# One turn of the modulation per feed-forward stage, in a kernel of two transformer blocks on one core

## The chip, the core and the metric

The kernel runs on one core of one Trainium2 chip. The core has TensorE (matmuls; in the profile PE for the matmuls and PEld for the loads of their weights), VectorE (DVE), ScalarE (ACT), GpSimd (POOL) and SyncE (SP), which issues nearly all transfers here. The engines run their own queues in order and wait for each other on semaphores. The metric is the device time of one execution in microseconds; a time given for a kernel is the median of its runs.

## What is computed

The reference is two transformer blocks of two layers each, at 256 tokens of 1024 channels in float32. The first block has four feed-forward parts, each a SwiGLU that is added to x with a factor of 0.5, with a mixer between:

```python
def swiglu(x, w_gate, w_up, w_down):          # 1024 -> 2752 -> 1024
    return (jax.nn.silu(x @ w_gate) * (x @ w_up)) @ w_down

# first block, per layer
x = x + 0.5 * swiglu(rms_norm(x, g[0]), ...)
x = x + mix
x = x + 0.5 * swiglu(rms_norm(x, g[2]), ...)
```

The second block needs, per layer, a modulation: six vectors of 1024 for the tokens and six for a context, which depend on nothing but its inputs c and c_ctx:

```python
sh1, sc1, g1, sh2, sc2, g2 = split_mod(silu(c)     @ w_mod[i] + b_mod[i])   # w_mod[i]: 1024 x 6144
ch1, cc1, cg1, ch2, cc2, cg2 = split_mod(silu(c_ctx) @ w_mod[i] + b_mod[i])
```

Since the products with `w_mod` don't depend on x, the kernel makes them beside the first block's work. The two halves of 6144 columns are cut into 24 groups of 512 columns. Twenty groups are made in the four feed-forward stages, five in each, and four in a mixer, in another way.

## The kernel before

**A feed-forward stage** is one call of `swiglu` (from L703). It loops over 22 steps f of 128 hidden channels. Each step has three weight tiles of 128x1024 (gate, up, down; 512 KB each), fetched by SP (`fetch`, L242) into a ring of four slots. For accuracy each tile is split into a high and a low part: ScalarE writes the high one (`split_hi`, L250), VectorE the low one (`split_lo`, L256). TensorE takes a tile in `three` with eight pairs of matmuls on the high part (L267, L268) and eight on the low part (L271), which wait for VectorE's split. `rise(f)` takes the gate and up tiles; VectorE scales the result (L858), ScalarE applies SiLU (L824), VectorE multiplies and splits the product (L863, L866, L868); `fall(f - 1)` adds the down tile of the step before into banks 0 to 3 of PSUM, which `open_banks` (L223, one matmul with zeros per bank) has cleared at the head of the stage. The last `fall(21)` goes by pairs of chunks (`three_by_pairs`, L310 to L314) after its tile's split is done, and VectorE adds the sums to x (`settle`, L846).

**The modulation in the stage.** Group g's weights (four transfers of 512 KB, L749) land in one of two places. TensorE makes the group after step f = 4, 8, 12, 16 and 20 (`modulate`, L785): for each of eight chunks c of 128 channels a matmul whose weights are 32 columns, of which the first two are c and c_ctx and the others zero, and which runs over 512 columns of `w_mod`. Chunk c goes to the 32 partitions from 32 * (c % 4) of bank 6, so four column groups work side by side; the first four matmuls start the bank, the last four add to it. In the profile each has two records, 16 to a group. One step later, at f = 5, 9, 13, 17 and 21, the group is turned: ScalarE copies bank 6 to SBUF (L829), TensorE sums the four strips and turns rows into partitions with four matmuls against `side`, a table of 128x2 (`turn`, L794, eight records, result in bank 7), and VectorE adds the bias and stores 4x2 columns in `mods` (L876). These stand on the queues like this:

- TensorE at step f: `rise(f)`, `fall(f - 1)`, the turn if one is due, the modulation's matmuls if a group is due.
- ScalarE: two splits, SiLU, the copy (which waits for the group's matmuls), the split of the next up tile.
- VectorE: splits and products, the split of the next up tile, then the add, which waits for the turn. At f = 21 there is no next up tile; the split of the last down tile stands behind the add.

The weights with the zeros lie where the inputs of `lam` (256 columns) were: `c_wide` gives eight blocks of 32 columns, filled once in `prepare`.

Of the kernel before, what the change touches and what calls it, by code (L numbers as in the profile page):

```python
# [21 lines left out]
ALU = mybir.AluOpType  # L22
AX = mybir.AxisListType.X

P = 128
D = 1024
KD = D // P
T = 256
FF = 2752
FT = -(-FF // P)  # L30
HD = 64
# [10 lines left out]
RING = 4  # L42
# [7 lines left out]
for _name, _n in (  # L50
    ("norm_g", 6 * KD), ("conv_w", CC * CONV_W), ("conv_b", CC), ("ln_g", CC), ("ln_b", CC),
    ("ev_q_g", 1), ("ev_k_g", 1), ("od_q_g", 1), ("od_k_g", 1), ("pool_scale", CC),
    ("b_mod", 2 * 6 * KD), ("norm1", 2 * KD), ("norm2", 2 * KD), ("subln", 1), ("final", KD),
    ("c", KD * 2), ("ev_sink", 8), ("swa_sink", 16), ("lam", 4 * HD),
):
    VEC[_name] = (sum(n for _, n in VEC.values()), _n)
VECS = sum(n for _, n in VEC.values())

CON = {}
for _name, _n in (("ident", P), ("rot", P), ("iota", P), ("cos", T), ("sin", T), ("side", 2), ("row_pick", 30), ("rows_pick", 30)):  # L60
    CON[_name] = (sum(n for _, n in CON.values()), _n)
CONS = sum(n for _, n in CON.values())

# [1 line left out]
def _constants():  # L65

    i = np.arange(P)
    con = np.zeros((P, CONS), np.float32)

    def put(name, a):  # L70
        o, n = CON[name]
        con[:, o:o + n] = a

    put("ident", np.eye(P))

    rot = np.zeros((P, P))
    for m in range(P):
        q = m % 32
        rot[m + 16 if q < 16 else m - 16, m] = -1.0 if q < 16 else 1.0
    put("rot", rot)  # L80
    put("iota", np.broadcast_to(i, (P, P)))
    put("side", i[:, None] % 32 == np.arange(2))
    column = np.arange(30)
    put("row_pick", i[:, None] // HD == column - 14)
    put("rows_pick", np.broadcast_to((column == 14) | (column == 15), (P, 30)))
    t = np.arange(T)
    inv = (np.float32(10000.0) ** (-np.arange(0, 32, 2, dtype=np.float32) / np.float32(32))).astype(np.float32)
    ar = (t // 64).astype(np.float32)[:, None] * inv
    ac = (t % 64).astype(np.float32)[:, None] * inv
    ang = np.concatenate([ar, ar, ac, ac], axis=-1)  # L90
    put("cos", np.concatenate([np.cos(ang).T] * 2))
    put("sin", np.concatenate([np.sin(ang).T] * 2))
    q, s = t[:, None], t[None, :]
    dist = q - s

    def mask(valid):
        return np.where(valid, 0.0, NEG)

    branches = [(dist >= 0) & (dist <= w) & (dist % d == 0) for w, d in ((128, 1), (512, 4), (2048, 16))]
    many = sum(b.astype(np.float32) for b in branches)  # L100
    start = np.clip(t % 64 - 8, 0, 48)
    near = (s % 64 >= start[:, None]) & (s % 64 < start[:, None] + 16)
    masks = np.stack([
        mask((dist >= 0) & (dist <= 127)), np.where(many > 0, np.log(np.maximum(many, 1)) / SCALE, NEG), mask(near),
        mask(np.abs(dist) <= 128),
    ]).astype(np.float32)
    masks = masks.reshape(4, 2, P, T).transpose(0, 2, 1, 3)
    count = np.stack([1.0 / np.minimum(t + 1, w).astype(np.float32) for w in POOLS]).astype(np.float32)
    return con, np.ascontiguousarray(masks).reshape(4, P, 2 * T), np.ascontiguousarray(
        np.broadcast_to(count, (P, CC, T)))  # L110
# [29 lines left out]
class Core:  # L140
# [59 lines left out]
    def c_wide(self):  # L200


        return self.v("lam").rearrange("p (c m) -> p c m", m=32)

    def region(self, first, *shape):

# [496 lines left out]
def swiglu(k, a, n, groups, part, gain, ahead):  # L703
# [10 lines left out]
    silu, hid, both, parts, h = k.region(0, 2, T), k.region(2 * T, 2, T), k.region(4 * T, 2, 2, T), k.hid, k.parts[part]  # L714
    inverse = inverse_norm(k).unsqueeze(1).to_broadcast([P, 2, T])
    acc = k.ps[:, 0:4].rearrange("p b (c t) -> p (b c) t", t=T)
    c_wide = k.c_wide()
    mods, bias = k.mods[:].rearrange("p l n m -> p (l n) m"), k.v("b_mod")
    mod_w = [k.region(8192 + s * RING * D, RING, D) for s in range(2)]
    assert L < FT - 1  # L720

    def gate_at(f):

# [10 lines left out]
    def group_made(f):  # L734

        return f // RING - 1 if f and f % RING == 0 and f // RING <= G else None

    def group_kept(f):

        return group_made(f - 1) if f else None  # L740

    with nc.Block() as block:
        @block.sync
# [15 lines left out]
        @block.tensor  # L759
        def _(pe):  # L760
            def rise(f):

                pe.wait_ge(scaled.sem, scaled.after(f - 1))
                for m, j in enumerate((gate_at(f), up_at(f))):
                    out = k.ps[:, 4 + f % 2, m * T:(m + 1) * T]
                    k.three(pe, j, 0, [(out, q, h[:, 0, q], h[:, 1, q]) for q in range(KD)],
                            True).then_inc(done.sem, 1)

            def fall(f):

                pe.wait_ge(ready.sem, ready.after(f + 1))
                j, odd = down_at(f), f % 2
                terms = [(acc[:, q], q, parts[:, odd, 0], parts[:, odd, 1]) for q in range(KD)]
                if f < FT - 1:
                    k.three(pe, j, 0, terms, False).then_inc(done.sem, 1)
                else:
                    k.three_by_pairs(pe, j, terms, summed, done)

            def modulate(g):

                pe.wait_ge(copied.sem, copied.after(g))
                pe.wait_ge(landed[g % 2].sem, landed[g % 2].after(16 * RING * (g // 2 + 1)))
                for c in range(KD):
                    q, r, m = c % 4, c // 2, c % 2
                    last = nc.tensor.matmul(k.ps[32 * q:32 * q + 32, 6], c_wide[:, c],  # L785
                                            mod_w[g % 2][:, r, m * RING * P:(m + 1) * RING * P], start=c < 4, stop=c >= 4)
                last.then_inc(modded.sem, 1)

            def turn(g):

                pe.wait_ge(copied.sem, copied.after(g + 1))
                pe.wait_ge(taken.sem, taken.after(g))
                for r in range(RING):
                    last = nc.tensor.matmul(k.ps[:, 7, 2 * r:2 * r + 2], k.scratch[:, r * P:(r + 1) * P],  # L794
                                            k.c("side"), start=True, stop=True)
                last.then_inc(turned.sem, 1)

            k.open_banks(range(4))
            for f in range(FT):
                rise(f)  # L800
                if f:
                    fall(f - 1)
                if group_kept(f) is not None:
                    turn(group_kept(f))
                if group_made(f) is not None:
                    modulate(group_made(f))
            fall(FT - 1)
            if gain is not None:
                pe.wait_ge(taken.sem, taken.after(G))
                for c in range(KD):  # L810
                    sum_squares(k, pe, c)

        @block.scalar
        def _(act):
            k.split_hi(act, up_at(0))
            root_of_inverse(k, act)
            for f in range(FT):
# [4 lines left out]
                act.wait_ge(scaled.sem, scaled.after(f + 1))  # L822
                act.wait_ge(hidden.sem, hidden.after(f - 1))
                nc.scalar.activation(silu[:, f % 2], both[:, f % 2, 0], ACT.Silu).then_inc(silus.sem, 1)  # L824
                g = group_kept(f)
                if g is not None:
                    act.wait_ge(modded.sem, modded.after(g + 1))
                    act.wait_ge(turned.sem, turned.after(g))
                    nc.scalar.activation(k.scratch[:, 0:RING * P], k.ps[:, 6], ACT.Copy).then_inc(copied.sem, 1)  # L829
                if f < FT - 1:  # L830
                    k.split_hi(act, up_at(f + 1))
# [10 lines left out]
        def _(dve):  # L842
# [9 lines left out]
            for f in range(FT):  # L852
# [16 lines left out]
                                        ALU.subtract).then_inc(ready.sem, 1)  # L869
                if f < FT - 1:  # L870
                    k.split_lo(dve, up_at(f + 1))
                g = group_kept(f)
                if g is not None:
                    at = groups[g] * RING
                    dve.wait_ge(turned.sem, turned.after(g + 1))
                    nc.vector.tensor_tensor(mods[:, at:at + RING], k.ps[:, 7, 0:2 * RING].rearrange("p (r m) -> p r m", m=2),  # L876
                                            bias[:, at:at + RING].unsqueeze(2).to_broadcast([P, RING, 2]),
                                            ALU.add).then_inc(taken.sem, 1)
            k.split_lo(dve, down_at(FT - 1))
            settle(0)  # L880
            settle(1)
# [5 lines left out]
                    settle(m + 2)  # L887
    for s in (scaled, silus, hidden, rounded, ready):
        s.ends(FT)
    for s in (modded, copied, turned, taken):  # L890
        s.ends(G)
    for m in range(2):
        landed[m].ends(16 * RING * ((G + 1 - m) // 2))
    summed.ends(KD // 2)
# [920 lines left out]
def prepare(k):  # L1815
# [4 lines left out]
    with nc.Block() as block:  # L1820
        @block.vector
        def _(dve):
# [9 lines left out]
            dve.wait_ge(lam.sem, lam.after(1))  # L1832
            nc.vector.tensor_scalar(k.lam[:, 7:8], k.lam[:, 4:5], -LAM_INIT, None, ALU.add)
            dve.wait_ge(copied.sem, copied.after(2))
            nc.vector.tensor_copy(k.c_wide()[:, :, 0:2], k.v("c").rearrange("p (c m) -> p c m", m=2))

        @block.scalar
        def _(act):
# [192 lines left out]
def _paired(a, heads, shared):  # L2031

    a = a.reshape(heads // shared // 2, 2, shared, -1)
    return a.transpose(0, 2, 1, 3).reshape(heads, -1)
# [12 lines left out]
def layouts(i):  # L2047

    out = {"x": _chunks(i["x"][0]), "ctx": _chunks(i["ctx_2"][0])}
    for name in ("gate", "up"):  # L2050
# [15 lines left out]
        "norm1": _columns(i["norm1_g_2"]), "norm2": _columns(i["norm2_g_2"]),  # L2066
        "subln": _columns(i["diff_subln_g_2"]), "final": _columns(i["final_g_2"]),
        "c": np.stack([_columns(i["c_2"]), _columns(i["c_ctx_2"])], axis=-1).reshape(P, -1),
        "ev_sink": rows(_paired(i["ev_sinks"], 8, 4)), "swa_sink": rows(_paired(i["swa_sink_2"], 16, 4)), "lam": rows(i["diff_lambda_2"]),
    }  # L2070
    out["vec"] = np.concatenate([vec[n] for n in VEC], axis=1)
    out["con"], out["masks"], out["counts"] = _constants()
# [49 lines left out]
```

## Time and profile before

| | us |
|---|---|
| three runs | 4441.82, 4443.00, 4447.25 |
| median | 4443.0 |
| the profiled execution, its own time | 4443.73 |
| its span, first to last instruction | 4442.0 |

Mean granted clock of TensorE over the span: 0.966 of full speed. Stage by stage the feed-forward parts take about 22 to 237, 423 to 637, 637 to 850 and 990 to 1199 us of the span.

In the rows below times are microseconds from the span's start. "x8" is the number of instructions merged in a row. What stands in brackets at the end of a timeline row is how long the engine was idle ahead of it and what ended that: `[1.48 <-DVE ring_lo L256]` is 1.48 us until VectorE's L256 wrote ring_lo. "issue" is idle time in which the engine waited for nothing that the profile shows. PEclk is the clock that TensorE was granted, as a share of full speed (1.00 is 2.4 GHz, 0.50 is 1.2 GHz).

### The profile page before, as it was taken

What the parts mean: (1) busy time and instruction counts of PE and PEld (TensorE: products, weight loads), DVE (VectorE), ACT (ScalarE), POOL (GpSimd) and SP (SyncE); (2) the same over time, 40 slices, a digit from 0 to 9 for tenths busy, and PEclk for the clock granted to TensorE, in tenths of its full rate; (3) what the DMA queues carried; (4) which work ended last, traced back from release to release, by engine and by line L of the source; (5) the groups of instructions that cost most, each with busy time, mean ns of one, the idle gap of its engine ahead of it and who ended that gap; (6) DMA issues with size and microseconds to landing.
All of it is one profiled execution on the core that took longest, in us unless ns stands there. A gap on an engine that the chain in (4) does not pass through costs nothing. (4 is left out here: it accounts for less than half of the span.)

```text
span 4442.0 us, 80986 instructions
## 1 busy us (share of the span) xinstructions
PE 4140.8 (93%) x30112; PEld 3783.9 (85%) x30112; DVE 3035.1 (68%) x5253; ACT 1803.5 (41%) x2654; POOL 37.9 (1%) x54
## 2 busy tenths in 40 slices
PE   8988999989888789999999899999996899999998
PEld 8956999959884589899888898998886699899887
DVE  5575565646523538887888588878884559887887
ACT  4324343333322434444333444443333444444333
POOL 0000000000000001000000010000000001000000
PEclk9988999989999999999999999999998999999999
DMA  6643666526430037655777476557772157556775
GB/s 228 211 140 103 225 201 226 185 79 230 150 104 19 29 119 228 184 177 177 235 234 233 148 229 181 176 182 235 233 235 66 58 172 228 166 174 199 236 234 183
DMA packets 299942, 783.42 MB, mean 176 GB/s; under 512 B 32800, under 2 KB 133152, under 8 KB 298912
## 3 DMA queue, kind: packets, MB, share of 16 engines
q1 hardware_dynamic: 299680, 779.77, 56.5%
q8 instruction: 183, 3.00, 0.3%
q14 instruction: 79, 0.65, 0.0%
HBM read 728.26 MB, written 51.38 MB: 176 GB/s over the span
## 5 line engine op out<-in xcount | busy, mean ns | idle before, releaser
L250 ACT ACTIVATE ring_hi<-ring 128x1024 fp32r<-128x1024 f32 x1163 | 1232.8, 1061 | 1927.5 <-PE banks L271 1239.5
L256 DVE TENSOR_TENSOR ring_lo<-ring,ring_hi 128x1024 fp32r<-128x1024 f32 x1163 | 1424.2, 1226 | 698.7 <-ACT ring_hi L250 686.5
L267 PE MATMUL banks<-h_parts,ring_hi 128*128 128x256 f32 x4824 | 1221.3, 290 | 86.8 <-ACT ring_hi L250 85.5
L268 PE MATMUL banks<-h_parts,ring_hi 128*128 128x256 f32 x4824 | 1198.3, 285 | 0.0
L267 PEld LDWEIGHTS banks<-h_parts,ring_hi 128*128 128x128 f32 x4824 | 936.9, 194 | 101.6 <-issue 52.1
L268 PEld LDWEIGHTS banks<-h_parts,ring_hi 128*128 128x128 f32 x4824 | 938.2, 194 | 0.3
L282 PE MATMUL banks<-h_parts,ring_hi 128*128 128x512 f32 x3048 | 763.5, 392 | 0.1
L271 PE MATMUL banks<-h_parts,ring_lo 128*128 128x256 f32 x4824 | 682.0, 284 | 0.9 <-DVE ring_lo L256 0.6
L282 PEld LDWEIGHTS banks<-h_parts,ring_hi 128*128 128x128 f32 x3048 | 548.2, 189 | 99.5 <-issue 1.5
L271 PEld LDWEIGHTS banks<-h_parts,ring_lo 128*128 128x128 f32 x4824 | 627.3, 193 | 2.5 <-DVE ring_lo L256 2.5
L285 PEld LDWEIGHTS banks<-h_parts,ring_lo 128*128 128x128 f32 x3048 | 415.8, 190 | 29.7
L285 PE MATMUL banks<-h_parts,ring_lo 128*128 128x256 f32 x3048 | 425.0, 282 | 0.0
L1691 DVE TENSOR_TENSOR scratch<-con,picks 128x1024 f32<-128x1024 f32 x192 | 235.2, 1225 | 128.1 <-PE banks L1573 128.1
L267 PE MATMUL banks<-h_parts_ctx,ring_hi 128*128 128x256 f32 x912 | 225.5, 285 | 0.0
L268 PE MATMUL banks<-h_parts_ctx,ring_hi 128*128 128x256 f32 x912 | 223.5, 283 | 0.0
L1573 PE MATMUL banks<-scratch 128*128 128x128 f32 x1536 | 202.6, 275 | 0.0
L1573 PEld LDWEIGHTS banks<-scratch 128*128 128x128 f32 x1536 | 187.9, 192 | 0.0
L267 PEld LDWEIGHTS banks<-h_parts_ctx,ring_hi 128*128 128x128 f32 x912 | 174.8, 192 | 8.6 <-issue 8.4
L268 PEld LDWEIGHTS banks<-h_parts_ctx,ring_hi 128*128 128x128 f32 x912 | 174.7, 192 | 0.1
L1702 DVE TENSOR_TENSOR scratch<-scratch,big 128x256 f32<-128x256 f32 x384 | 161.0, 419 | 19.9 <-DMA scratch<-act_store 19.1
L1707 DVE TENSOR_TENSOR h_parts<-scratch,h_parts 128x256 fp32r<-128x256 f32 x384 | 164.2, 428 | 13.1
L268 PE MATMUL banks<-hidden_parts,ring_hi 128*128 128x256 f32 x672 | 165.0, 284 | 0.0
(213 smaller groups left out, 3732.6 us busy)
## 6 DMA issues: line engine op xcount, KB each, us to landing
ring<-peer_u_dram SPq DMA_DIRECT2D x384, 512.0 KB, 4.1
ring<-peer_v_dram SPq DMA_DIRECT2D x384, 512.0 KB, 3.7
act_store<-acts_out SPq DMA_DIRECT2D x384, 128.0 KB, 3.2
scratch<-act_store SPq DMA_DIRECT2D x384, 128.0 KB, 3.5
ring<-ffn_gate_dram SPq DMA_DIRECT2D x88, 512.0 KB, 3.7
ring<-ffn_up_dram SPq DMA_DIRECT2D x88, 512.0 KB, 3.6
ring<-ffn_down_dram SPq DMA_DIRECT2D x88, 512.0 KB, 3.6
big<-mod_w_dram SPq DMA_DIRECT2D x80, 512.0 KB, 4.6
```

The lines of the kernel that those rows point to most:

```text
L250: self.nc.scalar.activation(self.hi[:, n % 2], self.ring[:, self.slot(j)], ACT.Copy).then_inc(self.count("tile_hi").sem, 1)
L256: self.nc.vector.tensor_tensor(self.lo[:, self.slot(j)], self.ring[:, self.slot(j)], self.hi[:, n % 2].bitcast(F32), ALU.subtract).then_in ...
L267: self.nc.tensor.matmul(out, w, b_hi, start=opens and m == 0, stop=False)
L268: self.nc.tensor.matmul(out, w, b_lo, start=False, stop=False)
L271: ins = self.nc.tensor.matmul(out, self.lo[:, self.slot(j), c * P:(c + 1) * P], b_hi, start=False, stop=opens and m == last)
L282: self.nc.tensor.matmul(out, self.hi[:, j % 2, c * P:(c + 1) * P], b_both, start=False, stop=False)
L285: ins = self.nc.tensor.matmul(out[:, 0:T], self.lo[:, self.slot(j), c * P:(c + 1) * P], b_hi, start=False, stop=False)
L1573: last = nc.tensor.matmul(k.ps[:, n % R, t * P:(t + 1) * P], marks[:, n % 2, 0, t], marks[:, n % 2, 1, t], start=True, stop=True)
L1691: nc.vector.tensor_tensor(marks[:, n % 2], iota, k.picks[:, 0:2, at].unsqueeze(3).to_broadcast([P, 2, B, NKEYS]), ALU.is_equal).then_inc(m ...
L1702: nc.vector.tensor_tensor(hid[:, r % 2], act_in[:, r % R], G[:, e], ALU.mult).then_inc(weighted.sem, 1)
L1707: nc.vector.tensor_tensor(h[:, 1, r % 2], hid[:, r % 2], h[:, 0, r % 2].bitcast(F32), ALU.subtract).then_inc(ready.sem, 1)
```

## The change

The five groups of a stage now gather in bank 6, each in two rows of its own in every strip, and are turned once, at step 21.

- c and c_ctx move from columns 0 and 1 to columns 8 and 9 of each block of 32. For group g the matmul's weights are the 32 columns from 8 - 2g, so that the two columns land in rows 2g and 2g + 1 and the other rows get zeros. Eight columns of zeros (`after_lam`) follow, since the last block's window reaches past its end.
- Every modulation matmul adds to the bank (start=False); `open_banks` opens bank 6 with the other four. The wait of `modulate` for the copy of the group before goes.
- `side` has ten columns instead of two. The one `turn` at f = 21 writes 4 x 10 columns; the turns at 5, 9, 13 and 17 go, with their copies and adds.
- VectorE's add at f = 21 is five adds of 4x2 columns, the last of which raises the semaphore.

The parts of the diff stand in the order constants, names, TensorE, ScalarE, VectorE.

```diff
-    ("c", KD * 2), ("ev_sink", 8), ("swa_sink", 16), ("lam", 4 * HD),
+    ("c", KD * 2), ("ev_sink", 8), ("swa_sink", 16), ("lam", 4 * HD), ("after_lam", 8),
...
-    put("side", i[:, None] % 32 == np.arange(2))
+    put("side", i[:, None] % 32 == np.arange(10))
...
-        return self.v("lam").rearrange("p (c m) -> p c m", m=32)
+        return self.v("lam").rearrange("p (c m) -> p c m", m=32)[:, :, 8:10]
+
+    def c_in_row(self, c, g):
+        first = VEC["lam"][0] + 32 * c + 8 - 2 * g
+        return self.vec[:, first:first + 32]
...
-    def group_kept(f):
-        return group_made(f - 1) if f else None
+    kept_at = L + 1
...
             def modulate(g):
-                pe.wait_ge(copied.sem, copied.after(g))
                 pe.wait_ge(landed[g % 2].sem, landed[g % 2].after(16 * RING * (g // 2 + 1)))
                 for c in range(KD):
                     q, r, m = c % 4, c // 2, c % 2
-                    last = nc.tensor.matmul(k.ps[32 * q:32 * q + 32, 6], c_wide[:, c],
-                                            mod_w[g % 2][:, r, m * RING * P:(m + 1) * RING * P], start=c < 4, stop=c >= 4)
+                    last = nc.tensor.matmul(k.ps[32 * q:32 * q + 32, 6], k.c_in_row(c, g),
+                                            mod_w[g % 2][:, r, m * RING * P:(m + 1) * RING * P], start=False,
+                                            stop=g == G - 1 and c >= 4)
                 last.then_inc(modded.sem, 1)
-            def turn(g):
-                pe.wait_ge(copied.sem, copied.after(g + 1))
-                pe.wait_ge(taken.sem, taken.after(g))
+            def turn():
+                pe.wait_ge(copied.sem, copied.after(1))
                 for r in range(RING):
-                    last = nc.tensor.matmul(k.ps[:, 7, 2 * r:2 * r + 2], k.scratch[:, r * P:(r + 1) * P],
+                    last = nc.tensor.matmul(k.ps[:, 7, 2 * G * r:2 * G * (r + 1)], k.scratch[:, r * P:(r + 1) * P],
                                             k.c("side"), start=True, stop=True)
                 last.then_inc(turned.sem, 1)
-            k.open_banks(range(4))
+            k.open_banks((0, 1, 2, 3, 6))
             for f in range(FT):
                 rise(f)
                 if f:
                     fall(f - 1)
-                if group_kept(f) is not None:
-                    turn(group_kept(f))
+                if f == kept_at:
+                    turn()
...
-                g = group_kept(f)
-                if g is not None:
-                    act.wait_ge(modded.sem, modded.after(g + 1))
-                    act.wait_ge(turned.sem, turned.after(g))
+                if f == kept_at:
+                    act.wait_ge(modded.sem, modded.after(G))
                     nc.scalar.activation(k.scratch[:, 0:RING * P], k.ps[:, 6], ACT.Copy).then_inc(copied.sem, 1)
...
-                g = group_kept(f)
-                if g is not None:
-                    at = groups[g] * RING
-                    dve.wait_ge(turned.sem, turned.after(g + 1))
-                    nc.vector.tensor_tensor(mods[:, at:at + RING], k.ps[:, 7, 0:2 * RING].rearrange("p (r m) -> p r m", m=2),
-                                            bias[:, at:at + RING].unsqueeze(2).to_broadcast([P, RING, 2]),
-                                            ALU.add).then_inc(taken.sem, 1)
+                if f == kept_at:
+                    dve.wait_ge(turned.sem, turned.after(1))
+                    rows = k.ps[:, 7, 0:2 * L].rearrange("p (r g m) -> p r g m", g=G, m=2)
+                    for g in range(G):
+                        at = groups[g] * RING
+                        last = nc.vector.tensor_tensor(mods[:, at:at + RING], rows[:, :, g],
+                                                       bias[:, at:at + RING].unsqueeze(2).to_broadcast([P, RING, 2]), ALU.add)
+                    last.then_inc(taken.sem, 1)
```

Here G is 5, L is 20 (the modulation's transfers), FT is 22 and RING is 4.

## Rows read from the trace of the kernel before

**Rows 1.** The page, part 1: busy time and share of each engine.
```profile
PE 4140.8 (93%) x30112; PEld 3783.9 (85%) x30112; DVE 3035.1 (68%) x5253; ACT 1803.5 (41%) x2654; POOL 37.9 (1%) x54
```

**Rows 2.** Sums by stretch: length, engines' busy time, PEclk, DMA share, GB/s.
```profile
26.00:222.00 196.00, 195.94 (x1631) 187.86 (x1631) 115.02 (x153) 76.47 (x90) 0.00 (x0) 1.00 0.67 218
...
998.00:1191.00 193.00, 192.94 (x1606) 184.86 (x1605) 114.11 (x152) 74.72 (x89) 0.00 (x0) 1.00 0.66 214
```

**Rows 3.** Waits in stage 0, 60 to 223 us: in total, times, longest.
```profile
ACT ring_hi L250 <- PE banks L271: 99.3, 51, 3.9
```

**Rows 4.** Timeline, weight loads, stage 0 (start, us, engine, line, operation).
```profile
70.04 1.03 PEld L271 LDWEIGHTS banks<-h_parts,ring_lo 128*128 128x128 f32 x8
...
72.92 1.03 PEld L271 LDWEIGHTS banks<-hidden_parts,ring_lo 128*128 128x128 f32 x8
...
76.69 1.03 PEld L271 LDWEIGHTS banks<-h_parts,ring_lo 128*128 128x128 f32 x8
```

**Rows 5.** The same view, last removed turn of stage 3.
```profile
1153.79 1.03 PEld L271 LDWEIGHTS banks<-hidden_parts,ring_lo 128*128 128x128 f32 x8
...
1157.55 1.03 PEld L271 LDWEIGHTS banks<-h_parts_ctx,ring_lo 128*128 128x128 f32 x8
```

**Rows 6.** The same view, one group of the modulation's matmuls.
```profile
63.41 0.16 PEld L785 LDWEIGHTS banks<-big,vec 128*32 128x32 f32 x8
63.87 0.13 PEld L785 LDWEIGHTS banks<-big,vec 128*32 128x32 f32 x4 [0.30 <-issue]
64.30 0.13 PEld L785 LDWEIGHTS banks<-big,vec 128*32 128x32 f32 x4 [0.30 <-issue]
65.27 0.19 PEld L267 LDWEIGHTS banks<-h_parts,ring_hi 128*128 128x128 f32 x1 [0.84 <-issue]
```

**Rows 7.** Groups of instructions by line: busy us, mean ns, idle before.
```profile
L1573 PE MATMUL banks<-scratch 128*128 128x128 f32 x1536 | 202.6, 275 | 0.0
```

**Rows 8.** Timeline, all engines, head of stage 0.
```profile
21.85 1.02 PE L223 MATMUL banks<-con,zeros 128*128 128x512 bf16 x4 [0.30 <-PEq L536]
...
22.71 0.19 PEld L268 LDWEIGHTS banks<-h_parts,ring_hi 128*128 128x128 f32 x1
...
28.73 0.69 DVE L858 TENSOR_TENSOR big<-banks,big 128x512 f32<-128x512 f32 x1 [2.45 <-issue]
...
30.61 1.02 PEld L271 LDWEIGHTS banks<-h_parts,ring_lo 128*128 128x128 f32 x8 [0.26 <-DVE ring_lo L256]
```

**Rows 9.** Timeline, all engines, tail of stage 0.
```profile
223.74 0.98 PEld L794 LDWEIGHTS banks<-con,scratch 128*128 128x128 f32 x8
...
224.85 0.17 DVE L876 TENSOR_TENSOR mods<-banks,vec 128x8 f32<-128x8 f32 x1 [1.28 <-PE banks L794]
224.93 1.22 DVE L256 TENSOR_TENSOR ring_lo<-ring,ring_hi 128x1024 fp32r<-128x1024 f32 x1
...
226.29 0.36 PE L310 MATMUL banks<-hidden_parts,ring_hi 128*128 128x256 f32 x1 [1.48 <-DVE ring_lo L256]
```

**Rows 10.** Timeline, VectorE, behind stage 3.
```profile
1198.98 0.40 DVE L1480 SCALAR_TENSOR_TENSOR gains<-mods,vec 128x8 f32<-128x8 f32 x4 [0.32 <-PEq L742]
```

**Rows 11.** Sums by stretch, tails of stages 1 and 2.
```profile
627.50:631.00 3.50, 3.50 (x17) 3.50 (x18) 1.23 (x2) 1.09 (x3) 0.00 (x0) 0.51 0.20 80
...
841.30:844.30 3.00, 3.00 (x19) 3.00 (x20) 1.70 (x4) 1.21 (x3) 0.00 (x0) 0.71 0.23 93
```

**Rows 12.** Timeline, turns and next block's first split, stages 0 to 2.
```profile
234.93 1.23 DVE L256 TENSOR_TENSOR ring_lo<-ring,ring_hi 128x1024 fp32r<-128x1024 f32 x1 [1.48 <-PEq L742]
...
624.94 0.98 PEld L794 LDWEIGHTS banks<-con,scratch 128*128 128x128 f32 x8
...
636.87 1.23 DVE L256 TENSOR_TENSOR ring_lo<-ring,ring_hi 128x1024 fp32r<-128x1024 f32 x1 [1.36 <-PEq L742]
...
838.75 0.98 PEld L794 LDWEIGHTS banks<-con,scratch 128*128 128x128 f32 x8
...
849.95 1.23 DVE L256 TENSOR_TENSOR ring_lo<-ring,ring_hi 128x1024 fp32r<-128x1024 f32 x1 [1.48 <-PEq L742]
```

More of the change, by code:

```diff
@@ L59 @@
 CON = {}
-for _name, _n in (("ident", P), ("rot", P), ("iota", P), ("cos", T), ("sin", T), ("side", 2), ("row_pick", 30), ("rows_pick", 30)):
+for _name, _n in (("ident", P), ("rot", P), ("iota", P), ("cos", T), ("sin", T), ("side", 10), ("row_pick", 30), ("rows_pick", 30)):
     CON[_name] = (sum(n for _, n in CON.values()), _n)
@@ L716, in swiglu @@
     acc = k.ps[:, 0:4].rearrange("p b (c t) -> p (b c) t", t=T)
-    c_wide = k.c_wide()
     mods, bias = k.mods[:].rearrange("p l n m -> p (l n) m"), k.v("b_mod")
     mod_w = [k.region(8192 + s * RING * D, RING, D) for s in range(2)]
-    assert L < FT - 1
+    assert L < FT - 1 and len(set(groups)) == 5
     def gate_at(f):
@@ L808, in _ @@
             if gain is not None:
-                pe.wait_ge(taken.sem, taken.after(G))
+                pe.wait_ge(taken.sem, taken.after(1))
                 for c in range(KD):
@@ L889, in swiglu @@
         s.ends(FT)
-    for s in (modded, copied, turned, taken):
-        s.ends(G)
+    modded.ends(G)
+    for s in (copied, turned, taken):
+        s.ends(1)
     for m in range(2):
@@ L1834, in _ @@
             dve.wait_ge(copied.sem, copied.after(2))
-            nc.vector.tensor_copy(k.c_wide()[:, :, 0:2], k.v("c").rearrange("p (c m) -> p c m", m=2))
+            nc.vector.tensor_copy(k.c_wide(), k.v("c").rearrange("p (c m) -> p c m", m=2))
         @block.scalar
@@ L2068, in layouts @@
         "c": np.stack([_columns(i["c_2"]), _columns(i["c_ctx_2"])], axis=-1).reshape(P, -1),
-        "ev_sink": rows(_paired(i["ev_sinks"], 8, 4)), "swa_sink": rows(_paired(i["swa_sink_2"], 16, 4)), "lam": rows(i["diff_lambda_2"]),
+        "ev_sink": rows(_paired(i["ev_sinks"], 8, 4)), "swa_sink": rows(_paired(i["swa_sink_2"], 16, 4)), "lam": rows(i["diff_lambda_2"]), "after_lam": np.zeros((P, 8), np.float32),
     }
```

## The prediction, made before the result was known

> **What bounds the kernel now.** I read the page's head first: TensorE's matmuls are busy for 93% of the span, every other engine far less [rows 1]. A mean over stages proves nothing, so the next view is the sums over the four feed-forward stages, the only ones whose loop is edited. From step 1's end to the last step but one, TensorE is busy for all but some 0.06 us of each stretch of 193 to 196 us, at a granted clock of 1.00, while the DMA share is 0.66 or 0.67: the first and the last of the four stand here, the other two read the same [rows 2]. The list of waits in stage 0 agrees: ScalarE's splits of the weight tiles wait for TensorE, to give a slot free (99.3 us in 51 waits), and no wait for a DMA stands in it [rows 3]. So inside the loop TensorE's own instructions are the time, and what is taken from its queue comes out one for one.
>
> **Turns removed.** A tile's last matmuls (L271) mark the pace. Their weight loads start at 70.04, 72.92 and 76.69 us [rows 4]: a tile without anything added takes 2.88 us, the one with a turn between takes 3.77. A turn costs 0.89 us. The fourth turn of the last stage gives 1157.55 - 1153.79 = 3.76 [rows 5], so it is the same all through. Of five turns a stage four go, in four stages: 16 x 0.89 = **14.2 us** out. With each go a ScalarE copy (L829) and a VectorE add (L876); both engines wait for TensorE here [rows 3], so they count as nothing. If TensorE were not the cover, the copy's and add's own time would matter, but it would only be a further gain.
>
> **The modulation's matmuls** keep their number, shape and place (20 groups of eight, two records each). Two things change: the 32 weight columns start 8 bytes earlier per group, and every matmul adds to an open bank, where the first four used to start it. The trace shows both kinds side by side. Of one group's 16 weight loads eight stand at 63.41 us, four at 63.87 and four at 64.30, and the next work's load at 65.27 [rows 6]; the last eight belong to the chunks that add today. Up to 64.30 two batches of four matmuls have passed in 0.89 us, from there to the next work another two, adding ones, in 0.97 with the change to the next work in it. One pace, some 0.45 us a batch: I take 0. The start address has no row of its own; but the loads stand ahead of their matmuls with 0.30 us idle before them [rows 6], so a slower load would be covered: 0 again.
>
> No DMA is moved. The loop will ask for its tiles a little sooner; the tile of 2.88 us above already runs with a modulation load beside it in every step, so I charge nothing.
>
> **The one turn left** is at step 21, where the fifth was. It has 10 columns instead of 2 in each of its four matmuls (eight records). The nearest row with more columns is L1573, where 1536 records of 128 columns are busy for 202.6 us [rows 7]: 0.132 us each, 1.06 for eight, against 0.89 for a turn. So 0 to 0.17 us a stage, and with 8 columns more rather than 126 I take 0.
>
> **Bank 6 opened.** One more L223 matmul (512 columns) at the head of each stage. Four of them start at 21.85 us and the second weight load of the work behind them (L268) follows at 22.71 [rows 8]: 0.86 / 4 = 0.22 us each. Is it covered? The third tile is late already: its L271 waits for the VectorE split behind L858, and L858 (28.73) waits for the up tile of step 0, which TensorE finishes [rows 8]. A later start moves that whole chain, so I charge it in full: 4 x 0.22 = **0.9 us** in (0 if hidden).
>
> **Five adds in place of one, in the tail.** This is where VectorE is not covered. At step 21 there is no up tile to split, so the add (L876) stands on VectorE's queue ahead of the split of the last down tile (L256), and TensorE's last product waits for that split: turn from 223.74, add at 224.85, split at 224.93, TensorE idle for 1.48 us until 226.29 [rows 9]. Four more adds push the split and all behind it, up to the stage's end. Their price: the split starts 0.08 us after the add started, though the add is shown as 0.17 long [rows 9]; and four adds of the same size in a row (L1480, 128x8) last 0.40 us in all [rows 10]; less 0.16 for the last one, that is 0.08 from start to start. So 4 x 0.08 x 4 stages = **1.3 us** in; were they not overlapped, 4 x 0.17 x 4 = 2.7.
>
> VectorE's rows thus show that a small add holds the next one up by 0.08 us. The Trainium skill (VectorE: DVE Perf Modes, "The TRN2 errata — SBUF-src ops pay a fixed extra latency per instruction") gives an operation that reads PSUM 120 cycles plus its elements, and says that many small tiles pay the fixed part each time. By that an add of 8 elements is 128 / 0.96 = 133 ns, an estimate from that page, and the adds would cost 16 x 0.133 = 2.1 us in place of 1.3; the sum would be 0.8 us worse. The trace disagrees as far as spacing goes, and I keep 0.08.
>
> Setup grows by two rows of 32 bytes a partition in two loads, done once: 0.
>
> **Sum:** -14.2 + 0.9 + 1.3 = **-12.0 us**. The profiled execution took 4443.73 us; so it would take 4431.7. The median of the three runs is 0.7 lower, 4443.0, and from there I forecast **4431.0 us**, 0.27% less.
>
> **What the clock may do.** In the tails TensorE's granted clock sometimes halves: 0.51 over 627.5 to 631 us in stage 1 and 0.71 over 841.3 to 844.3 in stage 2 [rows 11], each time behind the turn and the idle time after it. From the turn to the first split of the next block, stage 0 takes 11.19 us (223.74 [rows 9] to 234.93), stage 1 11.93, stage 2 11.20 [rows 12]. So one fall cost 0.74 us, the other nothing. The idle time grows by 0.3 us; up to three tails could newly pay 0.74 (2.2 us worse), one could stop paying (0.7 better).
>
> **Rivals.**
> *The gain is eaten (same).* No single row does it: the adds unoverlapped (2.7 instead of 1.3), three more tails at half clock (2.2) and the wider turn (0.7 for four) make 4.3 us, and 4443.0 - 12.0 + 4.3 = 4435.3, 0.17% less. For it: the tail is the one serial place, and all three bounds lie there. Against it: each is an upper end. That the change doesn't do what it says, because the turns were hidden and 14.2 us aren't there, is the other form: about 4445 (4443.0 + 0.9 + 1.3). The 3.77 against 2.88 speaks plainly against it.
>
> *The modulation's matmuls lose their overlap (slower).* Today four column groups run side by side: 16 records of about 0.6 us each pass in some 1.9 us. If matmuls that all add to one open bank had to follow each other there, each batch of four would take four paces of 0.45 us instead of one, 1.3 us more. Already one such batch in each of the 20 groups is 26 us, which gives 4443.0 - 12.0 + 26 = 4457; it decides from 12.0 / 20 = 0.6 us per group on. For it: the change makes every matmul adding. Against it: the batches that already add keep the pace [rows 6].
>
> **How the numbers follow.** Forecast 0.82, the gain eaten or hidden 0.13, overlap lost 0.05. The forecast's own ends: best, the opening hidden (-0.9) and the stage-1 fall gone (-0.7), 4429.4; worst, 4435.3 as above. The three runs before lie 1.2 below and 4.2 above their median, which moves a measured median too: 4427 to 4438 holds it 8 times in 10. A measurement of this kernel can tell about 0.2% (8.9 us) from no change, so faster means under 4434.1. The forecast has 3.1 us of room to that line, and I give a part of it to the middle: faster 0.77, same 0.18, slower 0.05.
>
> **What would show it.** In the profile after: tile spacing 2.88 us at steps 5, 9, 13 and 17, and 16 turns gone from L794's group, with four left at about 0.9 us; modulation steps still with 1.9 us for a group; one more opening matmul and the first products 0.22 us later; in each tail five adds 0.08 us apart and TensorE's idle time there near 1.8 us; all stages behind shifted and otherwise unchanged. If the spacing falls to 2.88 and the time doesn't follow, look at the four tails and at the granted clock; if the modulation's batches are further apart than 0.45 us, the slower rival holds.

## The result, and the profile after

Five runs of the changed kernel took 4422.1 to 4426.5 us, median **4424.6**; five of the kernel before, 4440.1 to 4447.3, median 4443.0. The ratio is 0.9956, 95% interval 0.9942 to 0.9971: 18.4 us less, where 12.0 had been forecast, and under the low end of the range. The profiled execution took 4422.1 us. Code lines behind `c_in_row` stand six lines lower: L250, L256, L267, L268 and L271 are now L256, L262, L273, L274 and L277; the modulation is L787, the turn L796, the add L877, the opening L229.

The loop first, in the weight loads of the timeline of the changed kernel, stage 0, the same stretch as [rows 4]:

```profile
71.10 1.03 PEld L277 LDWEIGHTS banks<-h_parts,ring_lo 128*128 128x128 f32 x8
...
73.94 1.01 PEld L277 LDWEIGHTS banks<-hidden_parts,ring_lo 128*128 128x128 f32 x8
...
76.79 1.03 PEld L277 LDWEIGHTS banks<-h_parts,ring_lo 128*128 128x128 f32 x8
```

Between the second and third row a turn used to stand: 3.77 us have become 2.85. That is 0.92 less, not 0.89, and the tile before passes in 2.84 instead of 2.88. The middle row shows where: the eight loads beside `hidden_parts` last 1.01 us, in [rows 4] 1.03. Only the down tiles do it; those on `h_parts` keep 1.03.

The whole loop shows in VectorE's splits, which are 1163 in both traces. The fifth and the 63rd of stage 0, before and after:

```profile
33.02 1.23 DVE L256 TENSOR_TENSOR ring_lo<-ring,ring_hi 128x1024 fp32r<-128x1024 f32 x1 [0.21 <-ACT ring_hi L250]
...
211.66 1.23 DVE L256 TENSOR_TENSOR ring_lo<-ring,ring_hi 128x1024 fp32r<-128x1024 f32 x1 [0.46 <-ACT ring_hi L250]
```

```profile
34.28 1.23 DVE L262 TENSOR_TENSOR ring_lo<-ring,ring_hi 128x1024 fp32r<-128x1024 f32 x1 [0.21 <-ACT ring_hi L256]
...
208.40 1.23 DVE L262 TENSOR_TENSOR ring_lo<-ring,ring_hi 128x1024 fp32r<-128x1024 f32 x1 [0.46 <-ACT ring_hi L256]
```

178.64 us have become 174.12, so 4.52 less; between the same two splits stages 1 to 3 are 4.52, 4.52 and 4.51 shorter. Four turns of 0.89 make 3.56 of it. The rest, nearly 1 us a stage, had not been forecast.

The other parts of the loop stand in the groups by line, the modulation before and after and the turn after:

```profile
L785 PE MATMUL banks<-big,vec 128*32 128x512 f32 x320 | 38.5, 598 | 0.0
```

```profile
L787 PE MATMUL banks<-big,vec 128*32 128x512 f32 x320 | 38.5, 598 | 0.0
...
L796 PE MATMUL banks<-con,scratch 128*128 128x10 f32 x32 | 3.8, 247 | 0.0
```

The modulation keeps its 320 records at 598 ns, and they are busy for 38.5 us as before; since records that overlap count once in the busy time, they overlap as much as they did. The four turns left (32 records) are busy for 0.12 us a record with ten columns.

The head and the tail of stage 0 in the timeline, as in [rows 8] and [rows 9]:

```profile
22.89 1.24 PE L229 MATMUL banks<-con,zeros 128*128 128x512 bf16 x5 [0.30 <-PEq L542]
...
23.97 0.19 PEld L274 LDWEIGHTS banks<-h_parts,ring_hi 128*128 128x128 f32 x1
...
220.37 0.98 PEld L796 LDWEIGHTS banks<-con,scratch 128*128 128x128 f32 x8
...
221.48 0.46 DVE L877 TENSOR_TENSOR mods<-banks,vec 128x8 f32<-128x8 f32 x5 [1.22 <-PE banks L796]
221.85 1.21 DVE L262 TENSOR_TENSOR ring_lo<-ring,ring_hi 128x1024 fp32r<-128x1024 f32 x1
...
223.22 0.45 PE L316 MATMUL banks<-hidden_parts,ring_hi 128*128 128x256 f32 x1 [1.77 <-DVE ring_lo L262]
```

From the first opening to the load of L274 it is 1.08 us, before 0.86: one opening costs 0.22. It is on the path: from the first split of each stage to the fifth it takes 0.21 or 0.22 us more than before. The split starts 0.37 us behind the first add, before 0.08: four adds cost 0.29, and TensorE's idle time grew from 1.48 to 1.77.

Behind that the clock: sums by stretch of this tail, before and after.

```profile
226.30:229.30 3.00, 3.00 (x25) 2.95 (x25) 1.93 (x4) 1.22 (x3) 0.00 (x0) 1.00 0.23 94
```

```profile
223.20:226.20 3.00, 2.98 (x14) 3.00 (x15) 0.77 (x2) 0.62 (x2) 0.00 (x0) 0.52 0.11 44
```

PEclk (third from the right) is 0.52, so most of this tail ran at the lower level, 1.2 GHz; before it had run at full clock, 1.00. From the turn's first load to the next block's first split it is 12.16 us (220.37 to 232.53), before 11.19: 0.29 for the adds and 0.7 for the clock. Of the other tails, stage 1's has such a fall before and after (0.51, 0.58), stage 2's no longer has one (0.71, 1.00) and stage 3's is new (1.00, 0.57).

One difference lies in no edited place. In the first mixer the modulation is made while the convolution runs. Sums over 300 to 348 us, the kernel before:

```profile
300.00:348.00 48.00, 44.57 (x121) 18.41 (x120) 39.62 (x101) 3.06 (x8) 0.00 (x0) 0.75 0.36 114
```

and after:

```profile
300.00:348.00 48.00, 37.36 (x128) 17.79 (x128) 40.48 (x103) 5.40 (x10) 0.00 (x0) 0.91 0.34 110
```

The granted clock is 0.75 in the one and 0.91 in the other. Following VectorE's splits, the two mixers of the first block are some 8 us shorter in this pair of profiles. It does not go with the turns: over the same 48 us the clock was 0.93 with all turns and the layout alone moved, and 0.72 in the change without the layout (both below). So this is a part of the scatter, and the comparison has to be made on many runs.

### The profile page after: what moved, and what is told of

Same layout as the page of the kernel before. It is cut to its first block and busy times, and to the rows that moved or that the text cites. A ratio compares the mean times of both kernels' runs of the same rounds, so it can differ in the third digit from the quotient of the medians.

```text
span 4420.3 us, 80656 instructions
## 1 busy us (share of the span) xinstructions
PE 4112.9 (93%) x29982; PEld 3762.7 (85%) x29988; DVE 3035.7 (69%) x5253; ACT 1795.8 (41%) x2638; POOL 37.9 (1%) x54
## 5 line engine op out<-in xcount | busy, mean ns | idle before, releaser
L256 ACT ACTIVATE ring_hi<-ring 128x1024 fp32r<-128x1024 f32 x1163 | 1232.9, 1061 | 1918.7 <-PE banks L277 1228.1
L262 DVE TENSOR_TENSOR ring_lo<-ring,ring_hi 128x1024 fp32r<-128x1024 f32 x1163 | 1424.1, 1226 | 675.8 <-ACT ring_hi L256 661.8
L273 PE MATMUL banks<-h_parts,ring_hi 128*128 128x256 f32 x4824 | 1221.3, 290 | 86.6 <-ACT ring_hi L256 85.3
L274 PE MATMUL banks<-h_parts,ring_hi 128*128 128x256 f32 x4824 | 1198.8, 285 | 0.0
L273 PEld LDWEIGHTS banks<-h_parts,ring_hi 128*128 128x128 f32 x4824 | 936.5, 194 | 101.3 <-issue 51.8
L274 PEld LDWEIGHTS banks<-h_parts,ring_hi 128*128 128x128 f32 x4824 | 938.0, 194 | 0.3
L277 PE MATMUL banks<-h_parts,ring_lo 128*128 128x256 f32 x4824 | 681.4, 284 | 0.9 <-DVE ring_lo L262 0.6
L277 PEld LDWEIGHTS banks<-h_parts,ring_lo 128*128 128x128 f32 x4824 | 627.4, 193 | 2.5 <-DVE ring_lo L262 2.5
L273 PE MATMUL banks<-h_parts_ctx,ring_hi 128*128 128x256 f32 x912 | 225.0, 284 | 0.0
L274 PE MATMUL banks<-h_parts_ctx,ring_hi 128*128 128x256 f32 x912 | 223.7, 283 | 0.0
L273 PEld LDWEIGHTS banks<-h_parts_ctx,ring_hi 128*128 128x128 f32 x912 | 173.8, 191 | 8.6 <-issue 8.4
L274 PEld LDWEIGHTS banks<-h_parts_ctx,ring_hi 128*128 128x128 f32 x912 | 174.0, 191 | 0.1
L273 PE MATMUL banks<-hidden_parts,ring_hi 128*128 128x256 f32 x672 | 162.2, 280 | 0.0
```

What stands on the lines that cost most here:

```text
L256: self.nc.scalar.activation(self.hi[:, n % 2], self.ring[:, self.slot(j)], ACT.Copy).then_inc(self.count("tile_hi").sem, 1)
L262: self.nc.vector.tensor_tensor(self.lo[:, self.slot(j)], self.ring[:, self.slot(j)], self.hi[:, n % 2].bitcast(F32), ALU.subtract).then_in ...
L273: self.nc.tensor.matmul(out, w, b_hi, start=opens and m == 0, stop=False)
L274: self.nc.tensor.matmul(out, w, b_lo, start=False, stop=False)
L277: ins = self.nc.tensor.matmul(out, self.lo[:, self.slot(j), c * P:(c + 1) * P], b_hi, start=False, stop=opens and m == last)
```

## The experiments

Theory A: the new table columns push `hidden_parts` 64 bytes further, and its place in SBUF sets the pace of its matmuls. Theory B: the pace comes from the modulation's new form or the missing turns. Theory C: everything beyond 12 us is the clock's chance. In the first four experiments the kernel before ran 27 times beside the variants: median 4441.6 us, 4435.7 to 4447.5.

**The layout alone.** The kernel before with 16 unused columns:

```diff
-    ("c", KD * 2), ("ev_sink", 8), ("swa_sink", 16), ("lam", 4 * HD),
+    ("c", KD * 2), ("ev_sink", 8), ("swa_sink", 16), ("lam", 4 * HD), ("after_lam", 8),
...
-    ("side", 2), ("row_pick", 30)
+    ("side", 2), ("after_side", 8), ("row_pick", 30)
```

> The kernel before, with five turns a stage, and only its constants grown by 16 columns (8 behind lam, 8 behind side, none of them used), so that all that lies behind them, hidden_parts among it, stands 64 bytes further on, as in the changed kernel. Theory A (the place of hidden_parts sets the pace of its matmuls): the down tiles pass in 2.82 to 2.85 us as after the change instead of 2.88, four groups of steps a stage are some 0.19 us shorter each, and the time is about 4 us lower, 4439 against 4443. Theory B (the pace comes from the modulation's new form or from the missing turns): down tiles at 2.88 and 4443. Theory C (all beyond 12 us is chance of the clock in the mixers): the same as B in the loops, the time anywhere within the runs of before.

Measured: 4438.1 us median, ratio 0.9992 (0.9983 to 1.0001). The time alone hardly tells it from no change; the timeline does (weight loads, stage 0):

```profile
70.42 1.03 PEld L271 LDWEIGHTS banks<-h_parts,ring_lo 128*128 128x128 f32 x8
...
73.26 1.01 PEld L271 LDWEIGHTS banks<-hidden_parts,ring_lo 128*128 128x128 f32 x8
```

2.84 us and 1.01, as after the change, with all five turns in place. Between the fifth and the 63rd split each of the four stages is 0.90 us shorter than before. Theory B falls, and theory C for this part.

**The change without the layout.** The changed kernel with its zeros moved to the end, so that `hidden_parts` is back in its old place:

```diff
-        self.zeros = sb("zeros", [P, P], BF16)
+        self.gap = sb("gap", [P, 48])
...
         self.hid = sb("hidden_parts", [P, 2, 2, T], F32R)
+        self.zeros = sb("zeros", [P, P], BF16)
```

> The changed kernel, with the table of zeros moved behind hidden_parts and a gap in its place, so that mods, scratch and hidden_parts stand where they stood before the change; the computation is that of the change. Theory A: down tiles at 2.88 us again, the turns gone, the time 14.3 less 0.9 less 1.0 = 12.4 us under before, 4430.6. Theory B: down tiles as after, time as after, 4424.6. Theory C: down tiles 2.88 or not, time within the runs of after (4422 to 4427).

Measured: 4428.8 us, ratio 0.9976 (0.9965 to 0.9986), 12.9 us under the 27 runs. The tiles:

```profile
73.54 1.03 PEld L278 LDWEIGHTS banks<-hidden_parts,ring_lo 128*128 128x128 f32 x8
...
76.42 1.03 PEld L278 LDWEIGHTS banks<-h_parts,ring_lo 128*128 128x128 f32 x8
```

2.88 us where the turn was, and 1.03. Between the two splits each stage is 3.55 or 3.56 us shorter than before, which is the price of four turns. This is the change as it had been costed, and its time is the forecast's 12.0 within its interval.

**One tensor alone.** 64 bytes ahead of `hidden_parts` only:

```diff
+        self.gap = sb("gap", [P, 16])
         at_hid = -(-nc.sbuf_base // 32) * 32
```

> The kernel before with a gap of 64 bytes ahead of hidden_parts alone (and of acts_out, which shares its place); scratch, mods and the constants stay. Theory A in its narrow form: the same pace of down tiles as the run that moves everything, 4439. If one of the other tensors that moved (ones, mods, scratch) is the cause: 2.88 us and 4443.

Measured: 4437.4 us, ratio 0.9994 (0.9985 to 1.0003), with the quick pace again:

```profile
69.59 1.03 PEld L272 LDWEIGHTS banks<-h_parts,ring_lo 128*128 128x128 f32 x8
...
72.44 1.01 PEld L272 LDWEIGHTS banks<-hidden_parts,ring_lo 128*128 128x128 f32 x8
```

2.85 us, and 0.93 us less between the two splits of every stage. The narrow form of theory A holds: it is the place of `hidden_parts`, not of the other tensors that moved.

**The tail.** The changed kernel with the split ahead of the adds:

```diff
                 if f == kept_at:
+                    k.split_lo(dve, down_at(FT - 1))
                     dve.wait_ge(turned.sem, turned.after(1))
...
-            k.split_lo(dve, down_at(FT - 1))
             settle(0)
```

> The changed kernel with VectorE's split of the last down tile ahead of the wait for the turn and the five adds. If the tail is serial through VectorE, as forecast, TensorE's idle time there (about 1.7 us after the change) falls to about 0.3, and four tails give 1.4 x 4 = 5.6 us: 4419. If something else ends the tail at the same time (ScalarE's high part, the sums), 0 to 2 us.

Measured: 4416.4 us, ratio to the kernel before 0.9945 (0.9931 to 0.9960), some 8 us under the changed kernel. Its tail in the timeline:

```profile
219.95 1.23 DVE L262 TENSOR_TENSOR ring_lo<-ring,ring_hi 128x1024 fp32r<-128x1024 f32 x1 [0.22 <-ACT ring_hi L256]
219.96 0.96 PE L796 MATMUL banks<-con,scratch 128*128 128x10 f32 x8
...
221.09 0.45 DVE L878 TENSOR_TENSOR mods<-banks,vec 128x8 f32<-128x8 f32 x5
...
221.32 0.36 PE L316 MATMUL banks<-hidden_parts,ring_hi 128*128 128x256 f32 x1 [0.41 <-ACT ring_hi L256]
221.52 0.28 PE L317 MATMUL banks<-hidden_parts,ring_hi 128*128 128x256 f32 x1
```

The split now runs beside the turn; TensorE waits 0.41 us instead of 1.77, which gives 1.36 x 4 = 5.4 us, and its next matmuls take 0.28 us, at full clock. The adds lie where nobody waits for them. VectorE was the end of this tail, as forecast; now ScalarE's high part ends the wait. The gain of 8 us is more than 5.4. In this profile the tails of stages 0, 1 and 2 all run at a clock of 1.00, where in the changed kernel those of stages 0 and 1 fell, and a fall cost some 0.7; the rest isn't separated from the scatter of five runs each.

**Other places.** How does the pace go with the place? Two variants of the kernel before, with other gaps ahead of `hidden_parts` (`[P, 8]` and `[P, 24]` in place of `[P, 16]`):

> The kernel before with a gap of 32 bytes ahead of hidden_parts, which then starts at a multiple of 128 bytes, as h_parts does. If the pace goes by the place within 128 bytes: down tiles at 0.120 us a matmul like the gate and up tiles on h_parts. If the shift of 64 bytes was special: as before, a mean of 0.120 with 0.122 and 0.117 in turn.

> The kernel before with a gap of 96 bytes ahead of hidden_parts, which then starts 64 bytes past a multiple of 128. If any start but those of before and of h_parts is quicker: 0.118 us a matmul, as with 64 bytes. If only a few places are quick: 0.120 or more.

and two at the kernel with the split first, with `h_parts` moved, and what lies behind it by 128 bytes:

```diff
+        self.gap0 = sb("gap0", [P, 8])
         self.parts = [sb("h_parts", [P, 2, KD, T], F32R),
...
+        self.gap1 = sb("gap1", [P, 24])
         self.x = sb("x_t", [P, KD, T])
```

(24 and 8 columns in the second.)

> The changed kernel with VectorE's last split ahead of the adds, and h_parts moved by 32 bytes, to the place within 128 bytes that hidden_parts has after the change; all that lies behind h_parts moves by 128 bytes and so keeps its place within 128. If the pace goes by the place of the moving operand whatever the tensor: gate and up tiles of the stages on h_parts (0 and 2) fall from 0.120 to 0.118 us a matmul, 88 tiles x 24 x 0.002 = 4 us, and the projections and the expert stages gain too, 20 us or more in all, under 4400. If it is a matter of hidden_parts alone: 0.120 and 4416.

> As the run before, with h_parts moved by 96 bytes, to the place within 128 bytes that hidden_parts had before the change. By place: matmuls on h_parts at 0.122 and 0.117 us in turn, no gain, 4416. By tensor: 0.120 and 4416. A gain as large as at 32 bytes would say that any place but a multiple of 128 is quicker for h_parts.

The first two gave 4436.3 and 4430.7 us in one run each; beside them the kernel before took 4436.1 to 4447.4 in 13 runs, so the first time says nothing by itself. The moves of `h_parts` gave 4379.6 us, ratio 0.9862 (0.9845 to 0.9878), and 4431.9, ratio 0.9974 (0.9965 to 0.9984): 37 us better and 16 us worse than 4416.4 without them. Two more runs put both tensors on chosen places (`gap0` of 16 and then 48 columns, 16 in `gap1`, and 8 ahead of `hidden_parts`):

> The changed kernel with VectorE's last split ahead of the adds, h_parts moved by 64 bytes and hidden_parts by 32, so that both start 64 bytes past a multiple of 128, where the down tiles were quickest (0.114 us a matmul). If the place within 128 bytes sets the pace for both tensors: 0.114 on h_parts too, against 0.117 at 32 bytes, and about as much again as that move brought, 4379 - 40 to 4379 - 60, so 4320 to 4340. If h_parts has another best place: no better than 4379.

> As the run with both tensors 64 bytes past a multiple of 128, but 64 bytes past a multiple of 256: h_parts moved by 192 bytes, what lies behind it by 256, hidden_parts by 288. So far the pace by place within 256 bytes is 0.119 at 0, 0.118 at 32, 0.114 at 64, 0.120 at 128, 0.117 at 160, 0.118 at 192, 0.120 at 224, for both tensors alike where both were tried. If the place within 256 bytes is the rule: 0.114 on both and some 30 to 50 us less than 4380. If the 0.114 of the one run was a matter of hidden_parts alone: 0.114 on hidden_parts only, and 4375.

They gave 4380.3 us, ratio 0.9857 (0.9837 to 0.9877), where the place within 128 bytes as the rule would have given 4320 to 4340, and **4330.2 us, ratio 0.9746 (0.9733 to 0.9759)**, the best version of this study. Its tiles:

```profile
64.84 0.98 PEld L280 LDWEIGHTS banks<-h_parts,ring_lo 128*128 128x128 f32 x8
...
67.56 0.98 PEld L280 LDWEIGHTS banks<-h_parts,ring_lo 128*128 128x128 f32 x8
...
70.28 0.98 PEld L280 LDWEIGHTS banks<-hidden_parts,ring_lo 128*128 128x128 f32 x8
```

2.72 us a tile in place of 2.88. The table has the mean time from one weight load to the next inside the tiles of stage 0 (60 to 205 us), worked out from the timeline's starts, over some 350 pairs on `hidden_parts` and 700 on `h_parts`; the place is the tensor's first byte modulo 256, from the sizes of what is allocated ahead of it.

| place | ns, tensor and run |
|---|---|
| 0 | 119.0 hidden_parts (32 bytes ahead of it) |
| 32 | 118.0 hidden_parts (after; layout alone; one tensor alone; split first) |
| 64 | 114.5 hidden_parts (96 bytes ahead of it); 114.4 and 114.5, both, best version |
| 128 | 119.4 to 119.8 h_parts (all runs that don't move it) |
| 160 | 116.7, both (h_parts moved by 32); 117.8 hidden_parts (h_parts moved by 96) |
| 192 | 117.8 and 117.7, both |
| 224 | 120.0 hidden_parts (before; change without the layout); 119.7 h_parts (moved by 96) |

A rule by the place within 128 bytes, on which several of these expectations stood, fails: 64 and 192 lie 128 apart and give 114.5 and 117.8 ns. The place within 256 bytes is not the whole rule either. In the two moves of `h_parts` by 32 and 96 bytes `hidden_parts` starts at the same byte and its weights lie where they did, and its matmuls took 116.7 and 117.8 ns.

Nor does the pace in stage 0 give the time of the kernel. Moved by 96 bytes `h_parts` keeps its 119.7 ns there, yet the kernel is 16 us slower. In the profiles what comes behind the four stages is 11 us longer: the matmuls on `h_parts` with 512 columns (L282 in the kernel before) go from 215.5 to 217.5 ns, 5.5 us in all, and those on the low part beside them (L285) take 5.0 us more. Of the 91 us between the profiles of the split-first kernel and the best version, some 62 come behind the four stages.

**The weights' place.** Is it the moving operand alone? The kernel before with `ring_hi`, the weights of L267 and L268, moved by 64 bytes, and 192 bytes behind it so that all else keeps its place within 256:

```diff
+        self.gap0 = sb("gap0", [P, 16])
         self.hi = sb("ring_hi", [P, 2, D], F32R)
+        self.gap1 = sb("gap1", [P, 48])
```

> The kernel before with ring_hi, the weights of two of the three matmuls per chunk, moved by 64 bytes, and all behind it by 256, so that h_parts, hidden_parts and ring_lo keep their places within 256 bytes. If the distance between weights and moving operand sets the pace: the matmuls on ring_hi change (on h_parts from 0.120 us to about 0.114, the pace at a distance of 192 that hidden_parts showed), those on ring_lo stay at 0.120. If the place of the moving operand alone sets it: all stay as before, and the time within the runs of before.

Measured: 4410.0 us in one run, beside 4444.9 of the kernel before. The loads on the high part (L269, L270) now follow at 0.12 or 0.11 us in turn, those on the low part keep 1.03 for eight:

```profile
68.66 0.19 PEld L270 LDWEIGHTS banks<-h_parts,ring_hi 128*128 128x128 f32 x1
68.78 0.19 PEld L269 LDWEIGHTS banks<-h_parts,ring_hi 128*128 128x128 f32 x1
68.90 0.19 PEld L270 LDWEIGHTS banks<-h_parts,ring_hi 128*128 128x128 f32 x1
69.02 0.19 PEld L269 LDWEIGHTS banks<-h_parts,ring_hi 128*128 128x128 f32 x1
69.13 0.19 PEld L270 LDWEIGHTS banks<-h_parts,ring_hi 128*128 128x128 f32 x1
...
69.25 1.03 PEld L273 LDWEIGHTS banks<-h_parts,ring_lo 128*128 128x128 f32 x8
```

From 68.66 to 69.13 four pitches take 0.47 us, 0.118 each. Over stage 0 (60 to 205 us) the loads on the high part beside `h_parts` follow at 117.0 ns, before at 119.6, and those on the low part at 119.2, before at 120.0. So both operands' places matter. The distance between them is not the whole rule: the same distance gave 115.1 ns in the loads on the high part beside `hidden_parts` (96 bytes ahead of it), and 117.0 here.

## Why the prediction was wrong

The direction and the mechanism held, and the forecast of less time by over 0.2% came true. One step failed: **"Setup grows by two rows of 32 bytes a partition in two loads, done once: 0."** I priced the two bigger tables as transfers and not as what they do to the addresses behind them. They pushed `hidden_parts` by 64 bytes, and its 24 matmuls a tile went from 120.0 to 118.0 ns: 22 down tiles x 4 stages x 24 x 2.0 ns = 4.2 us. The two experiments that move the layout alone measured 3.5 and 4.3 us. Each has an interval that reaches a ratio of 1, but the loops leave no doubt: the stages are 18.1 us shorter between their two splits after the change, 14.2 with the old layout, and 3.6 and 3.7 with the layout alone. With this term the sum is 14.2 + 4.2 - 0.9 - 1.2 = 16.3 us, and 4443.0 - 16.3 = 4426.7 lies just under the low end of the range. Without it the change measured 4428.8, inside. No row showed the place as a cause; but pace by tensor was there to be asked for (in stage 0 of the kernel before, the loads on the high part beside `hidden_parts` follow at 122 and 117 ns in turn, those beside `h_parts` at 120), and a change that grows a table allocated ahead of a matmul's operand should have had such a bound.

Step by step:

- *Turns, 14.2 us out:* right. With the old layout the spacing is 2.88 us where it was 3.77, and the four loops are 14.2 us shorter.
- *The modulation's matmuls, 0:* right, 38.5 us busy in both. The rival that they lose their overlap is dead.
- *The wider turn, 0 (bound 0.17 a stage):* right, 0.98 us of weight loads in both, and from them to the first add 1.11.
- *The opening, 0.9 in:* right, 0.22 us in the head, and on the path in all four stages.
- *The adds, 1.3 in:* 0.29 a tail, so 1.2. The estimate from the Trainium skill (VectorE: DVE Perf Modes, "The TRN2 errata — SBUF-src ops pay a fixed extra latency per instruction") was 0.133 us an add; measured is 0.29 / 4 = 0.07 from one add to the next, so the row was the better guide.
- *The clock:* two tails newly fell, stage 0's for 0.7 us, and stage 2's stopped, inside the bound that was given. What I left out are the mixers, where the clock's chance is larger than in the tails: in this pair of profiles some 8 us.

The layout's 3.5 and the change's 12.9 make 16.4 us, and the changed kernel lies 17.1 under the 27 runs before. The 18.4 comes from five runs on each side whose times spread by 4 and 7 us. The last 2 us fit the clock, though no run isolates it: all five runs of the changed kernel had a mean granted clock of 0.968 or 0.969, while the 27 of the kernel before range from 0.964 to 0.969, and of these the four at 0.965 took 4446.3 to 4447.5 us and the six at 0.969 took 4435.7 to 4438.2. If it was the clock, this part was luck, and it went the same way as the layout.

## What to carry to other kernels

A change that grows or moves a table also moves what is allocated behind it: before costing the edit, see which operands of the engine that bounds the kernel lie there, and measure the same shift alone. Where TensorE streams without gaps, try a few starts of its operands; here 288 bytes of padding in three gaps were worth 86 us, the change itself 17 or 18. And in a serial tail, look for work on the releasing engine's queue that nobody waits for, and put it behind the release.

## What the runs showed of the hardware that I had not expected

Matmuls of 128x128 weights on 256 fp32r columns took between 114.4 and 120.0 ns each at full clock with nothing changed but where operands start in SBUF; it changed with the place of the moving operand, much alike for two tensors but not by that place alone (116.7 and 117.8 ns with `hidden_parts` at one and the same byte), and it changed too when only the weights moved. In the kernel as a whole that is 4416.4 against 4330.2 us. The Trainium skill (TensorE: Matmul & The Clock Gate, "Step-by-step: what each phase is for") says that TensorE reads moving data and weights through two independent ports, so that loading the next weights doesn't take read bandwidth from the running matmul. No run here decides whether that holds: the pace changes when either operand moves, and that could come of the two reads meeting or of each being slower for itself at some places. What in the two places makes a pair quick or slow stays open; the distance alone was refuted.
